# First block's last eight modulation chunks as VectorE row sums in the merge, and another slot order for the query quads

## The edit

The eight chunks leave the stream, TensorE and ScalarE. Their weights join the tiles of the row sums: 32 new tiles of 128x1024 are summed in the merge's quads 0 to 6 (stage 0), and the 24 tiles of the second block that were summed in quads 4 to 11 are now summed in quads 7 to 11 (stage 1). A second diagonal build and a second pair of broadcast products (`mod_diag`, `mod_sum`) come in. `Q 0` now goes into place 0 and `Q 1` into place 1, directly behind the last head's units. The arena area of the old products and its memset are gone.

```diff
         order += [("F", h, h % 2), ("v", h, None)]
-    order += [("A", 0, 0), ("A", 1, 0), ("A", 2, 0), ("Q", 0, 1), ("A", 3, 0), ("Q", 1, 0)]
-    order += [("A", 4, 1), ("K", 0, 0), ("A", 5, 1), ("A", 6, 1), ("A", 7, 1)]
+    order += [("Q", 0, 0), ("Q", 1, 1), ("K", 0, 0)]
     order += [("B", i, 1 - i % 2) for i in range(6)]
...
-MOD_STAGE = (0, 24, 64, 96)
-MOD_TILES = (1, 2, 1)
-MOD_BUF = ([2048 + 1024 * i for i in range(3)], [24064 + 2048 * i for i in range(4)],
-           [23040 + 1024 * i for i in range(4)])
-MOD_DIAG = (5120, 22016, 21504)
+MOD_STAGE = (0, 32, 56, 96, 128)
+MOD_TILES = (1, 1, 2, 1)
+MOD_BUF = ([25600 + 1024 * i for i in range(3)], [2048 + 1024 * i for i in range(3)],
+           [24064 + 2048 * i for i in range(4)], [23040 + 1024 * i for i in range(4)])
+MOD_DIAG = (27648, 5120, 22016, 21504)
+MOD_BANK = (2, 6, 2, 2)
+MOD_COL = (0, 2, 2, 2)
...
-    loads, count = [], {}
+    loads, count, last = [], {}, {}
     for st, (bufs, n) in enumerate(zip(MOD_BUF, MOD_TILES)):
...
             count[b] = count.get(b, 0) + 1
-            loads.append((st, j, n, b, count[b], j - n * len(bufs) + n if i >= len(bufs) else None))
+            loads.append((st, j, n, b, count[b], last.get(b)))
+            last[b] = j + n
     return loads
...
             for k in range(KT):
-                ins = nc.vector.tensor_scalar(d[:, k, :], ident, cs[:, k, 2:3], None, ALU.mult)
+                ins = nc.vector.tensor_scalar(d[:, k, :], ident, cs[:, k, MOD_COL[st]:MOD_COL[st] + 1], None, ALU.mult)
             ins.then_inc(m_diag, 1)
...
             for c in range(2):
-                ins = nc.tensor.matmul(PS[:, 2 + c, :], ones, area(MOD_DIAG[st] + 512 * c, 512), start=True, stop=True)
+                ins = nc.tensor.matmul(PS[:, MOD_BANK[st] + c, :], ones, area(MOD_DIAG[st] + 512 * c, 512), start=True, stop=True)
             ins.then_inc(m_sum, 1)
...
                 v.wait_ge(m_in[b], 16 * turn)
-                nc.vector.tensor_tensor_reduce(w, w, PS[:, 2:4, :].rearrange("p a b -> p (a b)"), 1.0, 0.0,
-                                               ALU.mult, ALU.add, mod2[:, j:j + 1]).then_inc(m_used, 1)
+                row = PS[:, MOD_BANK[st]:MOD_BANK[st] + 2, :].rearrange("p a b -> p (a b)")
+                nc.vector.tensor_tensor_reduce(w, w, row, 1.0, 0.0, ALU.mult, ALU.add, mod_col(j, 1))\
+                    .then_inc(m_used, 1)
+
+        def mod_col(j, n):
+
+            return mod[:, 16 + j:16 + j + n] if j < 32 else mod2[:, j - 32:j - 32 + n]
...
-            a, b = MOD_STAGE[st], MOD_STAGE[st + 1]
-            v.drain()
-            nc.vector.tensor_tensor(mod2[:, a:b], mod2[:, a:b], V[:, V_ADAB2 + a:V_ADAB2 + b], ALU.add)
+            a, n_ = MOD_STAGE[st], MOD_STAGE[st + 1] - MOD_STAGE[st]
+            bias = V_ADAB + 16 + a if st == 0 else V_ADAB2 + a - 32
+            v.drain()
+            nc.vector.tensor_tensor(mod_col(a, n_), mod_col(a, n_), V[:, bias:bias + n_], ALU.add)
             v.drain()
             for r, s, n in rows:
-                norm_scales(r, ((mod2, s, n),))
+                norm_scales(r, ((mod if st == 0 else mod2, s, n),))
...
-        def ada_row(h):
-
-            return OA[:, HG - 1, :] if h < HG - 1 else hz[:, 0, 0:T]
-
-        def ada_products(pe, h, c):
-
-            u = UNIT_OF["A", 4 * (h - HG + 2) + c]
-            if c == 0:
-                pe.wait_ge(p_d, 4 * (h + 1 if h < HG - 1 else HG + 1) + 2)
-            for k in range(KT):
-                q, su = k % 4, u + k // 4
-                if q == 0:
-                    unit_wait(pe, su)
-                mm(PS[32 * q:32 * q + 32, 5, :], csq[:, k, 3 - c:35 - c],
-                   ring[slot(su)][:, q * 512:(q + 1) * 512], c == 0 and k < 4, c == 3 and k >= 4,
-                   a_p if c == 3 and k == KT - 1 else None, tile_position=(0, 32 * q))
-            places.append(w_pair[slot(u) // 2])
-
-        def ada_sums(pe, h):
-
-            pe.wait_ge(a_e2, 2 * (h - HG + 2) + 1)
-            pe.wait_ge(p_d, 4 * (h + 1 if h < HG - 1 else HG + 1) + 4)
-            for j in range(4):
-                mm(PS[:, 4, 4 * j:4 * j + 4], ada_row(h)[:, j * P:(j + 1) * P], C[:, C_SEL:C_SEL + 4], True, True,
-                   a_p if j == 3 else None)
-
-        def ada_evac(act, h, n):
-
-            act.wait_ge(a_p, 2 * (h - HG + 2) + n + 1)
-            if n == 0:
-                dst, src = ada_row(h), PS[:, 5, :]
-            else:
-                dst = hada[:, h % 2, :].rearrange("p (c j) -> p j c", j=4)
-                src = PS[:, 4, 0:16].rearrange("p (j c) -> p j c", c=4)
-            nc.scalar.activation(dst, src, ACT.Copy).then_inc(a_e2, 1)
-
-        def ada_dve(v, h):
-
-            v.wait_ge(a_e2, 2 * (h - HG + 2) + 2)
-            at = 16 * (h - HG + 3)
-            dst, b = mod[:, at:at + 16], V[:, V_ADAB + at:V_ADAB + at + 16]
-            nc.vector.tensor_tensor(dst, hada[:, h % 2, :], b, ALU.add)
-
-
-
         def level_pe(pe, h, lv):
...
             part_pe(pe, n, 2)
-            if n == HG:
-                pe.wait_ge(a_e2, 2)
             part_pe(pe, n, 3)
...
                 part_pe(pe, n, i)
-            if n == HG - 1:
-                ada_products(pe, h, 0)
-            elif n == HG:
+            if n == HG:
                 quad_done(n)
...
             if n < HG:
-                if n == HG - 1:
-                    ada_products(pe, h, 1)
                 values_pe(pe, n, 0)
...
             if n < HG:
-                if n == HG - 1:
-                    ada_products(pe, h, 2)
                 values_pe(pe, n, 1)
...
             out_pe(pe, h)
-            if n == HG - 1:
-                ada_products(pe, h, 3)
             if n < HG:
...
             square_sum(pe, h)
-            if n == HG - 1:
-                ada_sums(pe, h)
...
             for j in range(6):
-                if j < 4:
-                    ada_products(pe, HG - 1, j)
-                    flush(pe)
                 kv_pe(pe, j)
-                if j == 3:
-                    ada_sums(pe, HG - 1)
                 item_pe(pe, j)
...
                 n = HG + 2 + c
-                if c == 0:
-                    pe.wait_ge(a_e2, 4)
                 for i in range(1, 8):
...
                 item_dve(v, j)
-            ada_dve(v, HG - 1)
-            v.drain()
-            norm_scales(2, ((mod, 32, V_N2),))
             s = 6
...
             for i in range(1, 8):
-                if n == N_MERGE + 4 and i == 3:
+                if n == N_MERGE and i == 3:
                     mod_sum(pe, 0)
+                elif n == N_MERGE + 7 and i == 3:
+                    pe.wait_ge(gqa_out, 8)
+                    mod_sum(pe, 1)
                 part_pe(pe, n, i)
...
             sums_dve(v, N_MERGE)
-            made = 0
-
-            def steps(n):
-                nonlocal made
-                mod_steps(v, 0, made, n)
-                made += n
+            made = [0, 0]
+
+            def steps(k, n):
+                st = 0 if k < 7 else 1
+                n = min(n, MOD_STAGE[st + 1] - MOD_STAGE[st] - made[st])
+                mod_steps(v, st, made[st], n)
+                made[st] += n
...
                 n, b = N_MERGE + k, k // 4
-                if k == 4:
-                    v.wait_ge(p_p, 7 * n)
+                if k == 0:
+                    v.wait_ge(p_p, 7 * n + 1)
                     mod_diag(v, 0)
-                elif k > 4:
-                    steps(1 + k // 11)
+                elif k != 7:
+                    steps(k, 2)
                 last_sum_dve(v, n)
-                if k > 4:
-                    steps(1)
+                if k % 7:
+                    steps(k, 1)
                 mid_dve(v, n, 0)
...
                     out_sum(v, 0)
-                if k >= 4:
-                    steps(2 if k == 4 else 1)
-                if k == 11:
-                    mod_end(v, 0, ((3, 8, V_GMIX),))
+                steps(k, 2 if k != 7 else 4)
+                if k == 6:
+                    mod_end(v, 0, ((2, 32, V_N2),))
+                    mod_diag(v, 1)
+                elif k == 11:
+                    mod_end(v, 1, ((3, 8, V_GMIX),))
                 mid_dve(v, n, 1)
...
             swap_halves(pool, gqa_scores)
-            pool.wait_ge(p_p, 7 * (N_MERGE + 4))
-            pool.wait_ge(b_done, HG)
-            pool.dma_start(iota_s, iota).then_inc(in_pool, 16)
-            pool.dma_start(rw, router).then_inc(in_pool, 16)
...
-            tiles(0, 20)
+            pool.wait_ge(p_p, 7 * N_MERGE + 1)
+            tiles(0, 2)
+            pool.wait_ge(m_sum, 1)
+            tiles(2, 20)
+            pool.wait_ge(p_p, 7 * (N_MERGE + 4))
+            pool.wait_ge(b_done, HG)
+            pool.dma_start(iota_s, iota).then_inc(in_pool, 16)
+            pool.dma_start(rw, router).then_inc(in_pool, 16)
+            tiles(20, 50)
             pool.wait_ge(p_p, 7 * (N_MERGE + 10))
             pool.dma_start(xT[:, :, :], x).then_inc(in_pool, 16)
-            tiles(20, 24)
+            tiles(50, 56)
```

(54 more changed lines are left out.)

## The computation

```python
def modulation(cvec, w, b):                 # w: 1024 x 6144
    mod = jax.nn.silu(cvec) @ w + b
    return jnp.split(mod[:, None, :], N_MOD, axis=-1)

sh_a, sc_a, g_a, sh_f, sc_f, g_f = modulation(c, ada_w[l], ada_b[l])
y_lat, _ = token_mixer(modulate(x, norm1_g[l], sh_a, sc_a), ...)   # 8 recurrent heads, conv, attention, merge
x = x + g_a * y_lat
x = x + g_f * expert_choice_ffn(modulate(x, norm2_g[l], sh_f, sc_f), ...)
```

## The kernel as it stood

| | before |
|---|---|
| median of 3 runs | 3089.81 us (3088.14 to 3092.11) |
| profiled execution, its own time | 3090.44 us |
| its span in the trace | 3088.6 us |
| busy: PE / DVE / ACT | 2934.4 / 1619.1 / 714.1 us |
| granted TensorE clock, mean | 0.986 |
| idle PE from 500 to 700 us, longest single wait | 11.2 us, at 523 us |
| pair of broadcast products (L585) in the merge, in the chain that ended last | 1.72 us |
| 2 MB load of x on GpSimd's queue in the merge, issue to landing | 10.5 us |
| 512 KB tiles of the row sums beside it, issue to landing | 5.3 us |

### One profiled run, no edit

The page is one execution under the profiler, slowest core; times in us unless marked ns, Lnnn a source line. Parts: engine busy times, 40 slices in busy tenths (PEclk is TensorE's granted clock), DMA queues, the critical chain, the costliest instruction groups (busy, mean ns, idle before and its releaser), DMA issues.

```text
span 3088.6 us, 36276 instructions
## 1 busy us (share of the span) xinstructions
PE 2934.4 (95%) x14506; PEld 2192.0 (71%) x14506; DVE 1619.1 (52%) x2661; ACT 714.1 (23%) x1351; POOL 54.6 (2%) x104
## 2 busy tenths in 40 slices
PE   6999998999999999979999989999999998999998
PEld 5888887778656888844444434478888856888887
DVE  3777775446565456651011037555544467655545
ACT  3443443221365011020100013322000026200001
POOL 0000000000000000000000000000000020000000
PEclk8999999999999999989999999999999999999999
DMA  5100013222100244349999995202222261122221
GB/s 232 68 36 35 35 69 136 112 101 85 75 15 4 82 175 170 124 204 421 422 422 422 422 383 232 108 28 82 82 103 89 110 249 53 55 82 82 93 98 55
DMA packets 69448, 451.74 MB, mean 146 GB/s; under 512 B 7776, under 2 KB 9968, under 8 KB 19760
## 3 DMA queue, kind: packets, MB, share of 16 engines
q1 hardware_dynamic: 56144, 390.95, 31.7%
q0 software_dynamic: 12432, 56.40, 5.1%
q10 hardware_dynamic: 720, 2.29, 0.2%
HBM read 445.41 MB, written 2.10 MB: 145 GB/s over the span
## 4 chain that ended last, share of the span: by engine, by line
PE 83%; DVE 6%; DMA 5%; ACT 2%; DVEq 2%; issue 1%; PEld 1%; ACTq 0%; SPq 0%; PEldq 0%
PE PS L251 76%; DMA ring<-stream 3%; PE PS L1709 1%; PE PS L1594 1%; PEld PS L251 1%; DVE arena L1659 1%; PE PS L1692 1%; DVE stat L1718 1%; DMA arena<-adat 1%; DMA hT<-stream 1%; PE PS L2439 1%; DMA arena<-x 1%; DVE arena L1208 1%; PE PS L2419 1%; DVE PS L2770 0%
## 5 line engine op out<-in xcount | busy, mean ns | idle before, releaser
L251 PE MATMUL PS<-arena 128*128 128x256 f32 (+3 forms) x4960 | 985.8, 389 | 28.3 <-DVE arena L1208 15.6
L251 PEld LDWEIGHTS PS<-arena 128*128 128x128 f32 (+1 forms) x4960 | 745.9, 183 | 248.2 <-issue 150.8
L251 PE MATMUL PS<-arena,ring 128*128 128x256 f32 (+1 forms) x1992 | 467.1, 390 | 1.1 <-DVE arena L339 0.8
L251 PEld LDWEIGHTS PS<-arena,ring 128*128 128x128 f32 x1992 | 377.5, 190 | 75.7 <-issue 25.7
L251 PE MATMUL PS<-hT,ring 128*128 128x256 f32 (+1 forms) x1504 | 405.8, 425 | 11.6 <-ACT hT L418 6.2
L251 PEld LDWEIGHTS PS<-hT,ring 128*128 128x128 f32 x1504 | 288.3, 193 | 119.9 <-issue 82.2
L251 PE MATMUL PS<-xT,arena 128*128 128x256 f32 x1056 | 232.2, 379 | 0.0
L251 PEld LDWEIGHTS PS<-xT,arena 128*128 128x128 f32 x1056 | 200.6, 190 | 28.5 <-issue 1.4
L2193 DVE TENSOR_TENSOR arena<-arena,PS 128x512 f32<-128x512 f32 x16 | 11.0, 688 | 368.4 <-PE PS L251 368.4
L251 PE MATMUL PS<-hT,arena 128*128 128x256 f32 (+1 forms) x864 | 195.2, 442 | 1.3 <-DMA hT<-stream 1.3
L251 PEld LDWEIGHTS PS<-hT,arena 128*128 128x128 f32 (+1 forms) x864 | 134.2, 174 | 53.4 <-issue 37.7
(11 more groups left out here) (316 smaller groups left out, 2984.2 us busy)
## 6 DMA issues: line engine op xcount, KB each, us to landing
ring<-stream SPq DMA_DIRECT2D x233, 1024.0 KB, 7.1
arena<-stream SPq DMA_DIRECT2D x98, 1024.0 KB, 18.8
hT<-stream SPq DMA_DIRECT2D x32, 1024.0 KB, 18.7
arena<-adat POOLq DMA_DIRECT2D x56, 512.0 KB, 5.3
arena<-adat POOLq DMA_DIRECT2D x20, 1024.0 KB, 9.8
arena<-stream SPq DMA_DIRECT2D x8, 512.0 KB, 4.4
arena<-x ACTq DMA_DIRECT2D x4, 512.0 KB, 15.2
xT<-stream SPq DMA_DIRECT2D x2, 1024.0 KB, 20.8
```

What stands on the lines that cost most here:

```text
L251: ins = nc.tensor.matmul(out_, lhsT, rhs, start=start, stop=stop_, **kw)
```

## Measured

New time over old: 0.9892, so faster.

| | before | after |
|---|---|---|
| median of the runs | 3089.29 us (4 runs, 3088.14 to 3092.11) | 3056.81 us (4 runs, 3055.59 to 3062.35) |
| ratio after / before | | 0.9892 (0.9880 to 0.9904) |
| profiled execution, its own time / span | 3090.44 / 3088.6 us | 3055.59 / 3053.8 us |
| busy: PE / DVE / ACT | 2934.4 / 1619.1 / 714.1 us | 2915.0 / 1656.4 / 713.2 us |
| granted TensorE clock, mean | 0.986 | 0.991 |

The kernel is 32.5 us faster by the medians, 1.1%. In the trace the span fell by 34.8 us and TensorE's busy time by 19.4 us, so some 15 us are waits that went away; VectorE is busy 37 us longer.

The account below looks back on a forecast made before the run. TensorE was taken to bound the kernel around the change, except in head 6, where a load does. The terms 18.8 + 0.9 + 11.7 - 1.7 - 0.5 = 29.2 us gave 3060.6 us, range 3056 to 3068.

Parts of the forecast that it names:

- the wait behind the load queue: Head 6: VectorE waits 13.35 us for the first query quad's units behind three chunks; wait and four chunks cost 18.8 us.
- the chunks' own TensorE time: Query, key and value stage: chunks stand bare on TensorE, and removing four of them gives 11.7 us.
- everything behind the merge: Stages after the merge: the sum holds no term for them, neither gain nor loss.
- Head 6 falling to its neighbours' 60.3 us, and 0.9 us after it: Heads' stage: head 6 drops from 79.17 us, 18.8 us less, plus 0.9 us for the selecting products behind it.
- The merge losing 1.7 us for the broadcast products and 0.5 us for late tiles: Merge: second broadcast pair costs 1.7 us; diagonal build in quad 6 and shared load queue in quad 10 cost 0.5 us.
- the strongest counter-argument: Merge: tiles late in every quad, 3 us lost in each of 12, 36 us in all, giving 3096 us; slower had 0.02.

## Afterwards

### Why the time came out lower than predicted

The prediction was 3060.6 us, from a sum of 29.2 us; measured were 3056.81 us and 32.5 us. The direction and both main mechanisms, the wait behind the load queue and the chunks' own TensorE time, were right, and the total is 3.8 us off. Two steps missed: the query, key and value stage was priced at a gain of 11.7 us and gave 12.7 us, and everything behind the merge was taken as unchanged, where the first trace gained another 3.6 us and a second trace of the same kernel 0.2 us.

The main cause of the gain: eight modulation chunks left the weight stream and TensorE. Their units had stood in the load queue ahead of the first query quad's. VectorE had waited 13.35 us for that quad's units at its weight sums, and TensorE behind it 11.2 us. Exchanging only two names in the old queue's order, with all chunks kept, took 13.2 us off the time (3088.34 to 3075.16 us): the quad's loads were issued at 493.1 instead of behind the third chunk's at 498.2 us, and VectorE read them at 500.4 instead of 511.9 us. Together with the chunks' own time the last heads, the query, key and value stage and all before them became 32.9 us shorter in the trace, and the merge, which took the work over, 1.9 us longer.

Point by point:

- Head 6 falling to its neighbours' 60.3 us, and 0.9 us after it: right, 18.84 us and 0.89 us. Inside it, the query quad's place in the load queue is 13.7 us and the four chunks 5.1 us, as the kernel with the two names exchanged shows. Giving the quad its old slot pair back, without the chunks, cost 1.9 us in head 6.
- The query, key and value stage giving 11.7 us: this term was mis-sized. It gave 12.7 us. The sum took 33.6 us for the four key and value items without chunks; the stretch is 32.7 us from start to start. Next to their chunks the first three items had taken 7.89, 7.89 and 8.79 us; without them they took 7.72, 7.73 and 8.62 us, the last also the pace of the two later items, which never had a chunk. So each chunk had cost the item beside it 0.17 us on top of its own time, 0.7 us for four. Rounding the items up made 0.2 us, and 0.1 us was won ahead of the first item.
- The merge losing 1.7 us for the broadcast products and 0.5 us for late tiles: 1.9 us in all. The tiles were late, as the strongest counter-argument had it, six times and 10.0 us in all on VectorE, but the slack took it. The longest wait fell in quad 10, where the load of x shares the queue:

```profile
1211.87 1.22 DVE L598 CUSTOM_DVE_ANT_0 arena<-arena,PS 128x1024 f32<-128x1024 f32 x1 [4.42 <-DMA arena<-adat]
1213.01 0.68 DVE L825 TENSOR_TENSOR arena<-arena,PS 128x512 f32<-128x512 f32 x1
...
1216.34 1.23 DVE L808 TENSOR_TENSOR arena<-arena,ring 128x1024 f32<-128x1024 f32 x1
```

  This is VectorE's timeline in the changed kernel; L598 is a row sum and L808 the third weight sum of the next quad. Ahead of L808 VectorE otherwise waits up to 3.7 us for TensorE; here it follows without a wait, so most of the 4.4 us went into that slack. It started 0.36 us behind its usual period of 24.17 us, and the next one, at 1240.16 us, was on time again: TensorE ran on. With the 32 new sums left out altogether the merge was 1.91 us shorter, of which 1.7 us are the broadcast products.
- Left out of the sum: 0.5 us ahead of head 6, of which 0.1 us stands at head 0 already and 0.35 us came in head 4. The kernel with only the two names exchanged, which keeps the chunks, takes the longer time in head 4 too (60.68 us, against 60.32 to 60.34 us in the traces without chunks), so it isn't the queue order there. What it is stays open.
- Left out of it too, with no reason given: behind the merge the prediction took the rest of the kernel as unchanged. Up to there the trace is 31.0 us ahead, at the end 34.6 us in the first trace after and 31.4 us in a second one of the same kernel. The difference of 3.5 us sits in the second block's first attention, 236.8 us long in the one and 240.4 in the other, and there mostly in products that ran at a granted clock of 1.00 or of about 0.5. The experts' first products do the same: 7.09 us at 1.00 in the kernel before, 8.70 us at 0.58 to 0.59 in both traces of the changed one, which costs it 1.6 us there.

So of the 3.8 us by which the medians' time was missed, 1.8 us are sizes up to the merge (31.0 against 29.2 us, 1.0 of it the query, key and value stage). Another 0.5 us is the kernel before itself: its median was 3089.81 us when the sum was taken off it and 3089.29 us beside the changed kernel. The other 1.5 us are of the size of what the clock behind the merge does from run to run, though no run shows that they are its doing: in the later runs, beside the experiments, the gain by medians was 31.9 us (3088.34 to 3056.46). How often the short form of that attention comes, and whether the earlier start of the change makes it likelier, stays open; six traces are too few.

A page of the Trainium skill bears on the head's wait: "DMA: Bandwidth & Descriptors", in "Anatomy of one DMA — SWDGE (gpsimd) path", says that DMA engines don't wait on semaphores, and that any such wait happens on the issuing sequencer before dispatch. The traces agree: with the chunks gone and the quad in its old slots, VectorE could read it at 498.0 us, so those slots were free in time; with the chunks ahead of it in the list it could at 511.9 us only, and moved ahead of the third chunk at 500.4 us. In the kernel before, the load queue issued nothing from 483.5 to 498.2 us.

On the clock, the Trainium skill's page "TensorE: Matmul & The Clock Gate" ("What's actually happening") calls the number of slow products run-variable, so that the same kernel can show different ones. The two traces of the changed kernel agree, 4.58 and 6.89 us for the same 16 products.

### What to carry to other kernels

Look first for a period in the trace: head 6 took 79.2 us where every neighbour took 60.3, and that one subtraction gave 18.8 of the 32.5 us, before any row was costed. Where one queue loads in list order and each entry waits for its slot, an entry that waits holds up everything behind it, even where that has free slots, and its bytes load first; so look who first needs what stands behind. Here two names exchanged were worth 13 us. Work moved onto an engine that waits for the bottleneck in the same stage, here 41.5 us at one weight sum alone, can be nearly free (39 us cost 0.2 us), but it should be priced at the waits, per quad, and not by its busy sum.

### What the runs showed of the hardware

- One and the same set of 16 products, behind the same waits, took 4.58 us at a granted clock of 1.00 in one trace of the changed kernel and 6.89 us at 0.53 in the next. The stretch around it was 236.8 or 236.9 us long in two of six traces and 240.4 to 241.6 us in four. So one trace can be 3.5 us off the next of the same kernel, here a tenth of the whole gain.
- The same stands at the experts' first products: 32 products took 7.09 us at a granted clock of 1.00 in the kernel before and in the changed kernel without the new sums, and 8.70 to 8.78 us, with 0.57 to 0.59 in their first 4 us, in the other four traces. One of these is the kernel before with two names exchanged in its queue (8.74 us), so the slow form doesn't belong to the change. In the changed kernel's first trace:

```profile
1341.26 8.70 PE L253 MATMUL PS<-ring,arena 128*64 128x512 f32 x32 [0.37 <-issue]
```

- Chunks of 1.9 to 2.2 us set between the steps of a recurrence cost 1.3 us each (5.1 us for four), since TensorE waits there anyway; the same chunks between long products cost their full time and their waits, 12.7 us for four with their selecting products.
